# Neighbourhood attention: position bias and mask added by VectorE in PSUM in its maximum pass, not by products with the identity

### What is the reference?

```python
def neighbourhood_attention(q, k, v, k_ctx, v_ctx, rpb):
    ...
        bias = rpb[:, row_off[:, None, None], col_off[None, :, :]]
        bias = jnp.transpose(bias, (0, 2, 1, 3)).reshape(h, GRID_W, kh * kw).astype(jnp.float32)
        s_win = jnp.einsum('bqhd,biqjhd->bhqij', qr, k_win, preferred_element_type=jnp.float32)
        s_win = s_win.reshape(b, h, GRID_W, kh * kw) * scale + bias[None]
        s_ctx = jnp.einsum('bqhd,blhd->bhql', qr, k_ctx, preferred_element_type=jnp.float32) * scale
        p = jax.nn.softmax(jnp.concatenate([s_win, s_ctx], axis=-1), axis=-1).astype(v.dtype)
        ...
        return (jnp.einsum('bhqij,biqjhd->bqhd', p_win, v_win)
                + jnp.einsum('bhql,blhd->bqhd', p_ctx, v_ctx))
```

### Which lines change?

The bias is no longer a product. The host lays it out 512 wide for each item, with zeros for the context keys (4 MB, not 2), and the buffers behind it move up. VectorE replaces its maximum by one instruction that adds the bias to the 512 scores, writes the sum back to the same PSUM bank, and takes the negated maximum; it runs as a custom instruction and a read of its accumulator, as the one of the "banded" attention does already. ScalarE reads the same bank as before. The wait for the bias moves from TensorE to VectorE.

```diff
@@ host_inputs
     bias = bias.reshape(8, QT, P, SEQ).transpose(2, 0, 1, 3)
+    bias = np.concatenate([bias, np.zeros_like(bias)], 3)
@@ build_program
-        A_DFT, A_BIAS, A_FV, A_P, A_PT, A_OSB = 8192, 9472, 13568, 14592, 16128, 17664
+        A_DFT, A_BIAS, A_FV, A_P, A_PT, A_OSB = 8192, 9472, 17664, 18688, 20224, 21760
@@ softmax_items
-                        bias = W(A_BIAS, 8, QT * SEQ)[:, h, qt * SEQ:(qt + 1) * SEQ]
-                        items.append(([(0, 512, q[half, t2, q0:q0 + P], k[half, t2, :]), (0, SEQ, ident, bias)],
-                                      512, None, [v[:, kt, 64 * h:64 * h + 64] for kt in range(4)]))
+                        bias = W(A_BIAS, 8, QT * 512)[:, h, qt * 512:(qt + 1) * 512]
+                        items.append(([(0, 512, q[half, t2, q0:q0 + P], k[half, t2, :])], 512, bias, [v[:, kt, 64 * h:64 * h + 64] for kt in range(4)]))
@@ gpsimd
-                    pool.dma_start(W(A_BIAS, 4096), dram["bias"].rearrange("p a b c -> p (a b c)")).then_inc(S("bias_in"), 16)
+                    pool.dma_start(W(A_BIAS, 8192), dram["bias"].rearrange("p a b c -> p (a b c)")).then_inc(S("bias_in"), 16)
@@ scalar, exponential
-                    src = score_bank(kind, t)[:, 0:cols] if mask is None else W(B_SC, 3, 512)[:, t % 3, 0:cols]
+                    src = W(B_SC, 3, 512)[:, t % 3, 0:cols] if kind == "banded" else score_bank(kind, t)[:, 0:cols]
@@ vector, maximum
                     if mask is None:
                         dve.tensor_reduce(neg_max(n0 + t), score_bank(kind, t)[:, 0:cols], AX.X, ALU.max, negate=True)\
                             .then_inc(S("max_ready"), 1)
+                    elif kind == "window":
+                        if t == 0:
+                            dve.wait_ge(S("bias_in"), 16)
+                        src = score_bank(kind, t)[:, 0:cols]
+                        dve.tensor_tensor_reduce(src, src, mask, -1.0, -NEG, ALU.add, ALU.min, neg_max(n0 + t))\
+                            .then_inc(S("max_ready"), 1)
@@ tensor, mixer_a
-                    pe.wait_ge(S("bias_in"), 16)
                     pe.wait_ge(S("dft_outer_read"), 8)
                     softmaxes("window", "context")
```

### Where does the old version spend its time?

One profiled execution on the slowest core, in us unless ns is written; L12 is line 12 of the kernel. 1 busy time (PEld: TensorE's weight loads), 2 busy tenths in 40 slices (PEclk: granted clock), 3 DMA queues, 4 the chain that ended last, 5 costly groups with the idle time before them and its releaser, 6 DMA issues.

```text
span 2600.7 us, 36851 instructions
## 1 busy us (share of the span) xinstructions
PE 2515.3 (97%) x14366; PEld 2085.9 (80%) x14366; DVE 1543.8 (59%) x2428; ACT 588.1 (23%) x1163; POOL 5.0 (0%) x12
## 2 busy tenths in 40 slices
PE   7999999999999999999999789999999999999998
PEld 5777777867777777788888658888988999998887
DVE  5444445435544443655544637788687766778886
ACT  3000001133200000211100243521246522325401
POOL 0000000000000000000000000000000000000000
PEclk9999999999999999999999999999999999999999
DMA  6544544301345445322222203554543312445553
GB/s 272 183 174 167 183 173 167 113 17 36 143 163 177 179 164 184 118 98 95 94 95 97 80 29 122 186 190 162 171 146 106 106 66 74 138 144 184 188 195 110
DMA packets 89133, 356.80 MB, mean 137 GB/s; under 512 B 9840, under 2 KB 11120, under 8 KB 79408
## 3 DMA queue, kind: packets, MB, share of 16 engines
q1 hardware_dynamic: 87120, 349.32, 38.6%
q0 software_dynamic: 848, 4.67, 0.5%
q10 hardware_dynamic: 1040, 1.05, 0.1%
HBM read 353.95 MB, written 1.05 MB: 136 GB/s over the span
## 4 chain that ended last, share of the span: by engine, by line
PE 92%; DVE 5%; ACT 1%; issue 1%; DMA 1%; SPq 0%; DVEq 0%; ACTq 0%
PE lin L2089 19%; PE lin L2090 19%; PE lin L2091 19%; PE lin L2101 9%; PE lin L2102 4%; PE pair L2229 2%; PE pair L2344 2%; PE lin L2371 1%; PE lin L2105 1%; PE lin L2170 1%; PE lin L2174 1%; DVE work L1595 1%; PE pair L2731 1%; PE pair L2718 1%; PE lin L2171 1%
## 5 line engine op out<-in xcount | busy, mean ns | idle before, releaser
L2089 PE MATMUL lin<-h_all,whi 128*128 128x512 f32 (+1 forms) x1904 | 674.3, 354 | 12.3 <-DVE wlo L1516 7.1
L2090 PE MATMUL lin<-h_all,whi 128*128 128x512 f32 (+1 forms) x1904 | 661.8, 348 | 0.0
L2091 PE MATMUL lin<-h_all,wlo 128*128 128x512 f32 (+1 forms) x1904 | 660.9, 347 | 0.0
L1516 DVE TENSOR_TENSOR wlo<-raw_all,whi 128x1024 fp32r<-128x1024 f32 (+1 forms) x525 | 630.9, 1202 | 40.1 <-ACT whi L1251 16.3
L1515 DVE CAST whi<-raw_all 128x1024 fp32r<-128x1024 f32 (+2 forms) x402 | 271.1, 674 | 371.9 <-PE lin L2091 326.6
L2089 PEld LDWEIGHTS lin<-h_all,whi 128*128 128x128 f32 x1904 | 362.1, 190 | 98.9 <-issue 45.9
L2091 PEld LDWEIGHTS lin<-h_all,wlo 128*128 128x128 f32 x1904 | 362.0, 190 | 45.0
L2090 PEld LDWEIGHTS lin<-h_all,whi 128*128 128x128 f32 x1904 | 362.5, 190 | 42.7
L2089 PE MATMUL lin<-a_all,whi 128*128 128x512 f32 (+1 forms) x716 | 264.8, 370 | 14.0 <-DVE a_all L1565 9.3
L2090 PE MATMUL lin<-a_all,whi 128*128 128x512 f32 (+1 forms) x716 | 261.4, 365 | 0.0
L2091 PE MATMUL lin<-a_all,wlo 128*128 128x512 f32 (+1 forms) x716 | 260.9, 364 | 0.0
(11 more groups left out here) (363 smaller groups left out, 2975.4 us busy)
## 6 DMA issues: line engine op xcount, KB each, us to landing
raw_all<-w_up SPq DMA_DIRECT2D x176, 512.0 KB, 3.5
raw_all<-w_ada SPq DMA_DIRECT2D x64, 1024.0 KB, 4.8
raw_all<-w_down SPq DMA_DIRECT2D x64, 512.0 KB, 3.5
raw_all<-w_exp_up SPq DMA_DIRECT2D x64, 512.0 KB, 3.6
raw_all<-w_exp_down SPq DMA_DIRECT2D x32, 512.0 KB, 4.1
raw_all<-w_down SPq DMA_DIRECT2D x32, 384.0 KB, 3.1
raw_all<-w_b_qk SPq DMA_DIRECT2D x24, 512.0 KB, 3.5
raw_all<-w_b_conv SPq DMA_DIRECT2D x24, 512.0 KB, 3.5
```

The source lines that it names most:

```text
L1516: dve.tensor_tensor(wlo[s][:, 0:n], r[:, 0:n], whi[s][:, 0:n].bitcast(F32), ALU.subtract)\
L2089: pe.matmul(out_, a, hi[n], start=start and n == 0, stop=False)
L2090: pe.matmul(out_, a, lo[n], start=False, stop=False)
L2091: ins = pe.matmul(out_, b, hi[n], start=False, stop=stop and n == len(cols) - 1)
```

### How fast was the old version?

| what | value |
|---|---|
| median time, 3 executions | 2603.1 us (2600.32 to 2603.32) |
| the profiled execution, time and span | 2602.53 us, 2600.7 us |
| busy over the span: TensorE, VectorE, ScalarE | 97%, 59%, 23% |
| window attention, 556 to 588 us: TensorE, VectorE, ScalarE busy | 30.54, 11.89, 18.95 us |
| granted clock of TensorE in it | 1.00 |
| TensorE on the chain that ended last | 92% |
| bias: one load of 2 MB, issued at 438.0 us | landed 8.5 us later |

### What was expected?

TensorE was taken to bound the window attention: 8.6 us of products less 1.0 us for the first steps and 0.7 us for queueing saves 6.9 us, giving 2596.2 us, range 2592.5 to 2600.5.

### What happened to the run time?

New time over old: 0.9971, so close to no change.

| | before | after |
|---|---|---|
| median time, 12 executions each | 2603.58 us (2600.19 to 2607.19) | 2595.95 us (2593.46 to 2600.39) |
| ratio | | 0.9971, 95% interval 0.9963 to 0.9980 |
| span of the profiled execution | 2600.7 us | 2592.7 us |
| first score product of the window | 556.01 us | 554.78 us |
| first score product of the context | 588.20 us | 580.59 us |

The kernel is faster by 0.20 to 0.37%, 7.6 us by the medians. The window attention, where the change acts, is 6.38 us shorter. What follows it, from the first score product of the context to the first product of the projection, takes 22.98 us before (588.20 to 611.18) and 22.98 us after (580.59 to 603.57), so what the window gave is passed on whole.

What follows compares the result with a forecast made beforehand.

Steps and rivals of the forecast that it cites:

- What bounds the stage: Window attention: TensorE bounds it; steady steps hold only its scores with bias, turns and value products, 2.12, 0.87, 1.02 us.
- 8.6 us of products: Window attention: TensorE time that eight pairs lose with their bias products, all of it on the path.
- the first steps: First three pairs of the window: steps fall from 3.35 to about 2.6 us, giving 0.75 rather than 1.07 us each.
- queueing: Window attention: ScalarE's 18.95 us of work must fit into about 25 us, costing another 0.7 us.
- the 1.07 us a pair: Window attention: the bias products' part of the 2.12 us of scores with bias in each pair.
- the scores at 1.05 us: Window's first steps: time of the scores before the maximum and exponential, in a chain of 2.5 us.
- the exponential at 0.69 us: Window's first steps: ScalarE's one exponential, last part of the 2.5 us before the next pair's scores.
- VectorE's own part: Window's first steps: one add with maximum, 0.68 us and a read of 0.08 us, 0.76 us together.
- The way to the other side: Window: PSUM write-back makes VectorE's pass 1.4 us, steps grow to 5 us, ending near 2609 us; chance of slower 0.05.

### Why was the prediction right, and where its steps were off?

**What bounds the stage.** The prediction said that TensorE bounds the window attention. That holds: with the 32 identity products put back on 256 zeros (and TensorE's wait for the table, which had landed about 100 us before), all else left as in the changed kernel, the window grew from 25.81 to 32.33 us (32.19 in the original), and the kernel's time from 2595.95 to 2603.78 us (2603.58 in the original). The removed products are the cause of the whole gain, and the gain arrives at the end because what follows the window is also TensorE's: the context attention and the way to the projection took 22.98 us in both traces.

**The size.** The prediction took 8.6 us of products, subtracted 1.0 us for the first steps and 0.7 us for queueing, and came to 6.9 us and 2596.2 us. The window gave 6.38 us and the measured median is 2595.95 us. In the chain of waits the scores with bias did fall by about the 1.07 us a pair that it had, from 2.12 to 1.06 us. But the first three steps gave back 3 x 1.06 - 1.84 = 1.34 us and not 1.0, and the five steady ones 0.8 us and not 0.7. That the median lies only 0.25 us from the forecast is in part luck: the forecast was counted from 2603.1 us, the median of 3 executions, where 12 gave 2603.58, and the medians differ by 7.6 us, 1.2 us more than the window gave.

**The first steps.** The first three were to fall from 3.35 to about 2.6 us each, giving 0.75 us apiece; they gave 0.57, 0.57 and 0.70 us. Only two of them are a chain through three engines: they took 3.35 and 3.36 us and fell to 2.78 and 2.79 us. The third was TensorE's alone already, 4.08 us, and fell to 3.38 us, because half of its turns now wait about 0.2 us for ScalarE's copy of earlier turns (561.33 to 561.93 us; they start at about 562.05 us). The chain of the first two is scores 1.18, VectorE 0.68 and 0.07, ScalarE 0.79 us, and gaps of 0.02 to 0.04 us. The prediction put the scores at 1.05 us, the time from their start to the next product's, and not to their end. It put the exponential at 0.69 us without the read of its row sum behind it, and it counted no gaps. VectorE's own part was right, about 0.76 us to the exponential's start, although the pass takes 0.716 us and its read 0.142 us, not 0.68 and 0.08 us. With the sum written to SBUF they were 0.687 and 0.084 us and the window 25.79 us, so the place of the sum moves the pass and not the end. With no add at all the window was 25.68 us, so VectorE's new work costs 0.13 us of the path.

**The queueing: the right size for the wrong reason.** The prediction gave back 0.7 us in all because ScalarE's 19 us of work would queue up in a shorter stage. In the steady steps it doesn't: ScalarE waits for VectorE in each, 3.3 us in all five, and no piece of ScalarE stands in the chain there. (The 0.76 us of idle that the timeline puts to ScalarE before the turns' first weight load is the load unit's, while the score products run. The original's identity products, which wait for nothing from ScalarE, have the same 0.76 us.) What was given back, 0.15 us in each of the five steady steps, is TensorE's own: the turns take 1.02 us behind the 64-row score products, where they took 0.87 us behind the identity products. The slower turns go with the passage from 64-row to 128-row products, where the first weight load doesn't start early. The original had it too, at its first identity product, whose load and product both start at 576.26 us; so the 1.07 us priced for the removed products held a part that stays. From first product to first product the identity products held 0.97 us and the turns grew from 0.97 to 1.03 us, which gives the same 0.91 us. With products of only 64 columns put back, the turns were at 0.88 us again and the step went from 3.11 to 3.55 us; had ScalarE set the step, it would not have moved. So, in the chain's pieces, a steady step saved 1.06 - 0.15 = 0.91 us, five of them 4.54 us, and with 0.57 + 0.57 + 0.70 us that is the 6.38 us.

**The rest of the 7.6 us.** The two profiled spans differ by 8.0 us, 1.6 us more than the window gives. The granted clock explains most of it. The stage before the window makes 1.68 us and the part behind the projection's first product 0.39 us, less the 0.45 us by which the changed kernel came to that stage later. In the stage before the window, which the change doesn't touch, the view by stretches reads as follows, first in the original kernel, then in the changed one (stretch in us, its length, then busy us and instructions of TensorE, its weight loads, VectorE, ScalarE and GpSimd, the granted clock, DMA share, GB/s):

```profile
534.00:535.00 1.00, 1.00 (x4) 0.82 (x3) 0.00 (x0) 0.60 (x1) 0.00 (x0) 0.50 0.00 0
```

```profile
534.00:535.00 1.00, 1.00 (x6) 0.72 (x5) 0.00 (x0) 0.73 (x2) 0.00 (x0) 1.00 0.00 0
```

Both had left TensorE idle for 2.36 us just before. The original ran on at 0.50, that is 1.2 GHz, and needed 23.71 us from there to the window's first score (532.30 to 556.01); the changed one kept 2.4 GHz and needed 22.03 us (532.75 to 554.78). The lower clock doesn't go with the change: with the 256-column products put back, with the 64-column ones, and with the sum written to SBUF, all with the same 4 MB table, the clock was at 0.50 in the same stretch, and with the add left out it was at 1.00. A like dip at 612 to 614 us is in the original's trace alone of these two, and one at 650 to 655 us (0.66) in the changed kernel's alone. Single spans therefore carry a microsecond or two of this. The medians' 7.6 us have an interval of 5.2 to 9.6 us (by the ratio), which holds the window's 6.4 us; that the rest is more than scatter is not shown.

**The way to the other side.** The feared case, a pass of 1.4 us when it writes back to PSUM, did not come: it took 0.716 us.

The Trainium skill, "VectorE: DVE Perf Modes", section "The TRN2 errata — SBUF-src ops pay a fixed extra latency per instruction", gives an add of two float32 tensors as (N + 151)/0.96 ns, for 512 columns 691 ns. The pass here also takes the maximum and reads the scores from PSUM; the trace agrees where it writes to SBUF (687 ns) and has 716 ns where it writes in place.

### What carries over to other kernels?

Where TensorE alone makes up the chain of a stage, a product with the identity that only adds a table costs nearly its full time (here 0.91 us a step of the 1.06 us that the chain shows), and an engine that already reads the same bank for a maximum can add the table in that pass for nearly nothing (here 0.13 us for 16 items against 6.4 us). Price a removed product by the step, not by itself: measure from its first start to the next product's start, and see which exposed weight load it took on that will now fall on what stands in its place. Don't scale a small product that has a weight load of its own down by its columns: 64 columns took 0.125 us, 128 columns 0.109 us. Compare the stage's own length in the traces when the gain is near the scatter of the clock.

### What did the runs show of the hardware?

**In the window attention a weight load started early only where the shape of the array's tile stayed the same.** In the original kernel's timeline, first the products of the identity, then the turns, both with 128 x 128 tiles (128*128), then the value products (128*64):

```profile
576.26 0.73 PEld L2344 LDWEIGHTS pair<-work,base 128*128 128x128 f32 x4 [0.76 <-issue]
576.26 1.13 PE L2344 MATMUL pair<-work,base 128*128 128x256 f32 x4
577.02 1.01 PEld L2356 LDWEIGHTS lin<-base,work 128*128 128x128 f32 x8
577.23 1.04 PE L2356 MATMUL lin<-base,work 128*128 128x128 f32 x8
578.20 0.85 PEld L2371 LDWEIGHTS lin<-work 128*64 128x64 f32 x16 [0.17 <-issue]
578.20 1.09 PE L2371 MATMUL lin<-work 128*64 128x128 f32 x16
```

Behind the identity products the first load of the turns started 0.21 us before the first turn. Behind 64-row score products the first load and the first product start together: the identity products here (576.26 us), the turns in the changed kernel (574.92 us). The same holds for the value products behind the turns (578.20 us), where the rows stay at 128 and the columns go from 128 to 64. In the chain of waits the eight turns took 1.02 instead of 0.87 us where their first load did not start early, from first turn to first value product 1.03 instead of 0.97 us. The same 1.02 us stands in the original's context attention, where turns follow 64-row products. The Trainium skill, "TensorE: Matmul & The Clock Gate", section "Step-by-step: what each phase is for", says that a weight load is pulled ahead of running products when the row groups don't conflict or when it goes to the background weight buffer; the trace agrees behind products of the same tile shape, and where the shape changed no load was pulled ahead.

**A small product with its own load costs no less than one of twice its columns.** Four 64-column products, each with its own 128-column load, took 0.50 us, 0.125 us each, and eight 128-column turns 0.87 us, 0.109 us each. The Trainium skill, "TensorE: Matmul & The Clock Gate", section "LDWEIGHTS (loading the stationary operand)", gives a load as its columns / 1.2 ns, which makes an estimate of 107 ns for 128; the turns' 0.109 us agrees.

**In place in PSUM against PSUM to SBUF.** The same add with maximum took 0.716 us and 0.142 us for the read of its accumulator when it wrote to PSUM, 0.687 and 0.084 us when it wrote to SBUF; the exponential took 0.687 us from PSUM and 0.714 us from SBUF.
